# Small columns ahead of x, x in five parts, other engines for 1+scale and the own tokens' h

### What does this kernel compute?

```python
mod = silu(c) @ w_ada + b_ada
shift, scale, gate = jnp.split(mod, 3, axis=-1)
h = rms_norm(x, norm_g) * (1.0 + scale[:, None, :]) + shift[:, None, :]
proj = h @ w_in
x_lru, z_lru, q, k_cmp, v_cmp, k_slc, v_slc, k_win, v_win, gate_logits, z_nsa = split(proj)
y_lru = rms_norm(rg_lru(causal_conv(x_lru), ...), g_out_lru) * silu(z_lru)
y_nsa = rms_norm(nsa_branches(...), g_out_nsa) * silu(z_nsa)
return x + gate[:, None, :] * (concatenate([y_lru, y_nsa]) @ w_out)
```

### What was edited?

The loads of `c_row` and `cols` move from ScalarE's queue to the head of SyncE's, ahead of x, and x comes in five parts instead of four. VectorE adds more of the squares, so that TensorE sums three tiles instead of four. The product with 1+scale becomes a ScalarE operation (`row_scale`), and the own tokens' h is made on ScalarE block by block. On VectorE the reductions of block k stand right ahead of its normalisation, no longer one block ahead, and the low part of the first weight tile comes ahead of the first normalisation. Four warm-up matmuls instead of eight stand before `rs_mm` instead of behind it.

```diff
--- before.py
+++ after.py
@@ -66,7 +66,9 @@
 HI_SLOT = {0: 8, 3: 9}
 A_RAW, A_HL = 5, 3
 
-WARM = 8
+WARM = 4
+
+X_PARTS = ((0, 2), (2, 4), (4, 6), (6, 7), (7, 8))
 
 UNITS = 2 * PAIRS
 
@@ -195,7 +197,7 @@
 
     c_in, cols_in, late_in, bd_in, bg_in, xres_in, stored = [sem(n) for n in (
         "c_in", "cols_in", "late_in", "bd_in", "bg_in", "xres_in", "stored")]
-    x_in = [sem(f"x_in{n}") for n in range(4)]
+    x_in = [sem(f"x_in{n}") for n in range(len(X_PARTS))]
     w1_in = [sem(f"w1_in{w}") for w in range(2)]
     raw_in = {n: sem(f"raw_in{n}") for n in sorted({slots[0] for slots in ITEM_SLOTS if len(slots) == 1})}
     a_in = [sem(f"a_in{n}") for n in range(A_RAW)]
@@ -277,6 +279,7 @@
             eng.wait_ge(kv_mm, T)
         elif slot in (11, 12):
             eng.wait_ge(h_lo_ready, KC)
+            eng.wait_ge(own_ready, KC)
         elif slot in (4, 5):
             eng.wait_ge(a_lo_ready, KC)
         elif slot == 15:
@@ -293,8 +296,10 @@
         return dict(out=w_lo(p)[:], in0=raw_of(("w", p))[:].rearrange("p (k n) -> p k n", k=4), in1=w_hi(p)[:].bitcast(F32), op=ALU.subtract)
 
     def sync_program(sp):
-        for n in range(4):
-            sp.dma_start(xn[:, 2 * n:2 * n + 2, :], x_t[:, 2 * n:2 * n + 2, :]).then_inc(x_in[n], 16)
+        sp.dma_start(c_row[:], c_dram).then_inc(c_in, 16)
+        sp.dma_start(cols[:], cols_dram).then_inc(cols_in, 16)
+        for n, (k0, k1) in enumerate(X_PARTS):
+            sp.dma_start(xn[:, k0:k1, :], x_t[:, k0:k1, :]).then_inc(x_in[n], 16)
         for n, (kind, p) in enumerate(ITEMS):
             for slot in ITEM_SLOTS[n]:
                 slot_wait(sp, slot, (kind, p))
@@ -379,17 +384,23 @@
             item_wait(act, ("w", p))
             sc.activation(w_hi(p)[:], raw_of(("w", p))[:].rearrange("p (k n) -> p k n", k=4), ACT.Copy).then_inc(hi_done, 1)
 
-        act.dma_start(c_row[:], c_dram).then_inc(c_in, 16)
-        act.dma_start(cols[:], cols_dram).then_inc(cols_in, 16)
         act.wait_ge(cols_in, 16)
         sc.activation(c_t[:], c_col, ACT.Tanh, scale=0.5).then_inc(c_tanh, 1)
         act.wait_ge(c_mm, 1)
         sc.activation(c_b[:].rearrange("p (b n) -> p b n", b=2), ps[:, B_C[0]:B_C[0] + 2, :], ACT.Tanh, scale=0.5).then_inc(c_tanh, 1)
-        for n in range(4):
+        for n, (k0, k1) in enumerate(X_PARTS):
             act.wait_ge(x_in[n], 16)
-            if n >= 2:
-                act.wait_ge(x_sqsum, n - 1)
-            sc.activation(sq[n % 2][:], xn[:, 2 * n:2 * n + 2, :], ACT.Square).then_inc(x_sq, 1)
+            if n == 2:
+                act.wait_ge(x_sqsum, 1)
+            if n == 3:
+                act.wait_ge(x_sqsum, 2)
+            at = (0, 0, 0, 0, 1)[n]
+            sc.activation(sq[(0, 1, 0, 1, 1)[n]][:, at:at + k1 - k0], xn[:, k0:k1, :], ACT.Square).then_inc(x_sq, 1)
+
+        def row_scale(k):
+
+            act.wait_ge(mod_step, 2 * k + 1)
+            sc.activation(s1[:, k:k + 1], mod[:, k, 1:2], ACT.Identity, scale=ng_col[:, k:k + 1], bias=ng_col[:, k:k + 1]).then_inc(s1_ready, 1)
 
         def a_high(k):
             act.wait_ge(a_in[k % A_RAW], 16 * (k // A_RAW + 1))
@@ -403,16 +414,21 @@
         act.wait_ge(rs_root, 1)
         sc.activation(root[:], bank(B_SS)[:, 64:64 + T], ACT.Sqrt, scale=1.0 / D, bias=eps[:, 0:1]).then_inc(rs_root, 1)
         a_high(0)
+        row_scale(0)
         for k in range(KC):
 
             act.wait_ge(t_ready, k + 1)
+            act.wait_ge(mod_step, 2 * k + 2)
             sc.activation(h_hi[:, k, :], xn[:, k, :], ACT.Identity, bias=mod[:, k, 0:1]).then_inc(h_hi_ready, 1)
             if k + 1 < KC:
                 a_high(k + 1)
+            sc.activation(h_own[:, k, :], xn[:, k, S0:S], ACT.Identity, bias=mod[:, k, 0:1]).then_inc(own_ready, 1)
             if k < CT:
 
                 act.wait_ge(masks_ready, 1)
                 sc.activation(lru_h[:, k, :], keep[:], ACT.Copy, scale=cols_a[:, k, R_CB:R_CB + 1]).then_inc(cb_ready, 1)
+            if k + 1 < KC:
+                row_scale(k + 1)
         hi(PKV[0])
         hi(PKV[1])
         act.wait_ge(lam_ready, 1)
@@ -610,14 +626,19 @@
         link(v.tensor_scalar(slot_c[:], slot_c[:], first_sb, MASKED, ALU.is_lt, ALU.mult))
         v.tensor_scalar(valid[:], own_slot[:], first_sb, 2.0 * STRIDE - 1, ALU.subtract, ALU.is_ge).then_inc(masks_ready, 1)
         v.scalar_tensor_tensor(out=lam_abs[:], in0=lam, scalar=-1.0, in1=lam, op0=ALU.mult, op1=ALU.max).then_inc(lam_ready, 1)
-        for n in range(4):
-
-            dve.wait_ge(x_sq, n + 1)
-            v.tensor_tensor(sq_sum[:, n, :], sq[n % 2][:, 0, :], sq[n % 2][:, 1, :], ALU.add).then_inc(x_sqsum, 1)
         dve.wait_ge(c_tanh, 2)
         for b in range(2):
             cols_b2 = slice(b * 512, b * 512 + 512)
             v.scalar_tensor_tensor(out=c_b[:, cols_b2], in0=c_b[:, cols_b2], scalar=1.0, in1=bank(B_C[b]), op0=ALU.add, op1=ALU.mult).then_inc(cb_step, 1)
+        for n in range(2):
+            dve.wait_ge(x_sq, n + 1)
+            v.tensor_tensor(sq_sum[:, n, :], sq[n][:, 0, :], sq[n][:, 1, :], ALU.add).then_inc(x_sqsum, 1)
+        dve.wait_ge(x_sqsum, 2)
+        v.tensor_tensor(sq_sum[:, 0, :], sq_sum[:, 0, :], sq_sum[:, 1, :], ALU.add).then_inc(x_sqsum, 1)
+        dve.wait_ge(x_sq, 3)
+        link(v.tensor_tensor(sq_sum[:, 2, :], sq[0][:, 0, :], sq[0][:, 1, :], ALU.add))
+        dve.wait_ge(x_sq, 4)
+        v.tensor_tensor(sq_sum[:, 2, :], sq_sum[:, 2, :], sq[1][:, 0, :], ALU.add).then_inc(x_sqsum, 1)
 
         def modulate(k):
 
@@ -626,9 +647,6 @@
             for part in (1, 0):
                 v.tensor_tensor_reduce(out=r[:, part], in0=r[:, part], in1=c_b[:], scale=0.5, scalar=b_col[:, part, k:k + 1], op0=ALU.mult, op1=ALU.add,
                                        accum_out=mod[:, k, part:part + 1]).then_inc(mod_step, 1)
-            dve.wait_ge(mod_step, 2 * k + 1)
-            v.scalar_tensor_tensor(out=s1[:, k:k + 1], in0=mod[:, k, 1:2], scalar=1.0, in1=ng_col[:, k:k + 1],
-                                   op0=ALU.add, op1=ALU.mult).then_inc(s1_ready, 1)
 
         def normalise(k):
             dve.wait_ge(s1_ready, k + 1)
@@ -653,17 +671,15 @@
         link(v.reciprocal(root[:], root[:]))
         v.tensor_tensor(rs_diag[:], ident[:].unsqueeze(1).broadcast_to([P, T, P]), root[:].unsqueeze(2).broadcast_to([P, T, P]),
                         ALU.mult).then_inc(diag_ready, 1)
+        a_low(0)
+        dve.wait_ge(rs_mm, 1)
         for k in range(KC):
-            if k + 1 < KC:
-                modulate(k + 1)
-            if k == 0:
-                dve.wait_ge(rs_mm, 1)
+            if k:
+                modulate(k)
             normalise(k)
-            a_low(k)
+            if k:
+                a_low(k)
             h_low(k)
-        h_wait(dve, KC - 1)
-        dve.wait_ge(h_hi_ready, KC)
-        v.tensor_tensor(h_own[:], h_hi[:, :, S0:S].bitcast(F32), h_lo[:, :, S0:S].bitcast(F32), ALU.add).then_inc(own_ready, 1)
         for p in PKV:
             v.tensor_tensor(**low(dve, p)).then_inc(lo_done, 1)
 
@@ -974,12 +990,18 @@
             last = mm(bank(B_C[b]), ones[0:1, :], c_row[:, b * 512:b * 512 + 512], start=True, stop=True)
         last.then_inc(c_mm, 1)
 
-        for n in range(4):
-            pe.wait_ge(x_sqsum, n + 1)
+        for n in range(3):
+            if n == 2:
+                pe.wait_ge(x_sq, 5)
+            else:
+                pe.wait_ge(x_sqsum, 3 + n)
+            squares = (sq_sum[:, 0], sq_sum[:, 2], sq[1][:, 1])[n]
             for t in range(T):
-                last = mm(bank(B_SS)[:, 64 + t:65 + t], sq_sum[:, n, t * P:(t + 1) * P], ones[:, 0:1], start=(n == 0 and t == 0),
-                          stop=(n == 3 and t == T - 1))
+                last = mm(bank(B_SS)[:, 64 + t:65 + t], squares[:, t * P:(t + 1) * P], ones[:, 0:1], start=(n == 0 and t == 0),
+                          stop=(n == 2 and t == T - 1))
         last.then_inc(ss_mm, 1)
+        for _ in range(WARM):
+            mm(bank(B_X[0])[:, 0:P], ones[:], blocks[:], start=True, stop=True)
         pe.wait_ge(diag_ready, 1)
         mm(bank(B_RS), ones[:], rs_diag[:].rearrange("p t n -> p (t n)"), start=True, stop=True).then_inc(rs_mm, 1)
 
@@ -997,8 +1019,6 @@
             last.then_inc(a_done, 1)
 
 
-        for _ in range(WARM):
-            mm(bank(B_X[0])[:, 0:P], ones[:], blocks[:], start=True, stop=True)
         pe.wait_ge(cb_step, 2)
         for k in range(KC):
             phase_a(k)
@@ -1050,7 +1070,7 @@
                 kv_low(t, 0, s)
 
         pe.wait_ge(late_in, 32)
-        pe.wait_ge(own_ready, 1)
+        pe.wait_ge(own_ready, KC)
         for k in range(KC):
             rows = slice(k % 2 * OWN, k % 2 * OWN + OWN)
             last = mm(ps[rows, B_G24, 0:NG], h_own[:, k, :], w24[:, k, :], start=(k < 2), stop=(k >= KC - 2))
```

### What does the profiler show before the change?

How to read it: one execution, slowest core, us unless ns; L and a number is a source line. 1 busy time by engine, 2 the same in 40 slices (tenths; PEclk the granted TensorE clock), 3 DMA queues, 4 the chain that set the end, 5 groups by cost and what they waited for, 6 DMA issues and landing times.

```text
span 186.1 us, 2435 instructions; the slowest of 8 cores (180.2 to 186.1 us)
## 1 busy us (share of the span) xinstructions
PE 156.6 (84%) x896; PEld 114.6 (62%) x896; DVE 132.4 (71%) x300; ACT 74.4 (40%) x126; POOL 5.7 (3%) x20
## 2 busy tenths in 40 slices
PE   3439799999999999999999962995279999999940
PEld 1039497788888899496746841254267875794510
DVE  2069899999999899997880073054899992482594
ACT  2093244443378000016372476049942312336320
POOL 3000000000010330000000000000000000000000
PEclk9999999888888899999999997599555558999995
DMA  6999999999927999991000019974999620000002
GB/s 156 228 275 335 343 342 328 344 330 329 343 95 220 312 299 272 349 359 60 0 0 4 0 32 306 283 280 95 338 312 329 282 56 5 0 0 4 0 0 56
DMA packets 7247, 35.83 MB, mean 193 GB/s; under 512 B 1922, under 2 KB 2178, under 8 KB 3908
## 3 DMA queue, kind: packets, MB, share of 16 engines
q1 hardware_dynamic: 7090, 35.63, 59.5%
q10 hardware_dynamic: 146, 0.06, 0.2%
HBM read 35.42 MB, written 0.26 MB: 192 GB/s over the span
## 4 chain that ended last, share of the span: by engine, by line
PE 65%; DVE 11%; DMA 10%; ACT 7%; issue 4%; ACTq 0%; SPq 0%; DVEq 0%
PE ps L994 15%; PE ps L1013 6%; DMA raw<-w_p 5%; PE ps L1202 5%; PE ps L1024 4%; DMA cols_sb<-cols 4%; PE ps L1025 4%; PE ps L1034 4%; PE ps L1072 4%; PE ps L1102 4%; PE ps L980 4%; PE ps L1211 3%; PE ps L1191 3%; DVE raw L627 2%; DVE a_lo L642 1%
## 5 line engine op out<-in xcount | busy, mean ns | idle before, releaser
L994 PE MATMUL ps<-h_hl,a_hi 128*128 128x512 f32 x96 | 32.8, 426 | 0.4 <-DVE h_hl L647 0.2
L994 PEld LDWEIGHTS ps<-h_hl,a_hi 128*128 128x128 f32 x96 | 19.9, 210 | 5.2 <-issue 1.2
L994 PE MATMUL ps<-h_hl,a_lo 128*128 128x512 f32 x48 | 20.3, 423 | 0.0
L627 DVE CUSTOM_DVE_ANT_0 raw<-raw,c_b,cols_sb 128x1024 f32<-128x1024 f32 x16 | 19.9, 1280 | 0.0
L1013 PE MATMUL ps<-raw,h_own 128*64 128x512 f32 x48 | 15.3, 778 | 3.4 <-DMA raw<-w_p 3.4
L1024 PE MATMUL ps<-hi,h_hl 128*128 128x256 f32 x64 | 16.9, 302 | 0.0
L1025 PE MATMUL ps<-hi,h_hl 128*128 128x256 f32 x64 | 15.8, 286 | 0.0
L507 ACT ACTIVATE sc_sb<-sc_sb,negmax 128x512 f32<-128x512 f32 x8 | 5.7, 719 | 19.5 <-DVE negmax L880 19.5
L880 DVE CUSTOM_DVE_ANT_0 sc_sb<-ps,bias 128x512 f32<-128x512 f32 x8 | 5.5, 686 | 11.2 <-PE ps L1191 11.2
L409 ACT ACTIVATE h_hl<-xn,mod 128x512 fp32r<-128x512 f32 x8 | 5.8, 724 | 18.9 <-DVE xn L635 18.9
L1024 PEld LDWEIGHTS ps<-hi,h_hl 128*128 128x128 f32 x64 | 12.5, 195 | 0.9 <-issue 0.9
(11 more groups left out here) (225 smaller groups left out, 279.0 us busy)
## 6 DMA issues: line engine op xcount, KB each, us to landing
raw<-w_p SPq DMA_DIRECT2D x12, 1024.0 KB, 12.8
raw<-ada SPq DMA_DIRECT2D x8, 1024.0 KB, 14.6
w<-w SPq DMA_DIRECT2D x2, 2048.0 KB, 14.9
raw<-gate_w SPq DMA_DIRECT2D x4, 1024.0 KB, 12.6
a_raw<-w_a SPq DMA_DIRECT2D x8, 384.0 KB, 15.3
xn<-x_t SPq DMA_DIRECT2D x4, 512.0 KB, 8.4
bd<-w_rg SPq DMA_DIRECT2D x4, 64.0 KB, 7.9
x_res<-x_own SPq DMA_DIRECT2D x1, 256.0 KB, 3.5
```

Source lines behind the costliest of these rows:

```text
L627: v.tensor_tensor_reduce(out=r[:, part], in0=r[:, part], in1=c_b[:], scale=0.5, scalar=b_col[:, part, k:k + 1], op0=ALU.mult, op1=ALU.add, ...
L994: last = mm(dst, w[k % A_HL][:, cols], a[:, k, :], start=(k == 0 and n == 0), stop=(k == KC - 1 and n == 2))
```

### How long did it take before?

| | |
|---|---|
| two timed runs | 185.28 and 187.8 us, median 186.54 us |
| profiled execution, its time / its span on the slowest core | 187.93 us / 186.1 us |
| spans of the eight cores | 180.2 to 186.1 us |
| TensorE matmul busy | 156.6 us (84%), 896 matmuls |
| VectorE busy | 132.4 us (71%) |
| ScalarE busy | 74.4 us (40%) |
| chain that ended last | TensorE 65%, VectorE 11%, DMA 10%, ScalarE 7% |
| `phase_a` on TensorE (L994) | 32.8 + 20.3 us busy in two groups |
| reductions of `modulate` (L627) | 16 on VectorE, 1,280 ns each |
| sums of the squares on TensorE (L980) | 7.0 us busy, 5.4 us idle ahead of them |

### What was predicted before the run?

VectorE was taken to set the pace from the first block on. Its +2.2 us, less about 0.35 from the front and 0.79 of idle time, left +1.1: forecast 187.5 us, between 184.9 and 189.8, 0.82 for within 2%.

### Did it help?

Slower: a run takes 1.2% more time than it did.

The changed kernel takes 189.13 us in the median of 25 runs (187.29 to 191.76), the kernel before 186.93 us in the median of 24 (184.7 to 188.66): a ratio of 1.012, 95% interval 1.0081 to 1.0159. It is slower by 2.2 us, and that is clear of the noise though under 2%.

What follows compares the result with a forecast made beforehand.

Steps and rivals of the forecast that it cites:

- the reductions: On VectorE, the second block's two reductions, formerly run while the root was spread, now stand behind the first block: +2.4 us.
- The rise that it added up: Delay left for the key and value matmuls and all that follows on TensorE: +1.1 us.
- The front gives back only 0.1 to 0.6 us: Ahead of the first block: ready at 24.6 or 25.1 us against 25.18, though the root gains two microseconds.
- half a microsecond: In the front: the first weight tile may come this much later, making the first block ready at 25.1 us, not 24.6.
- VectorE needs 2.2 us more from the first low part of h to the split of the key and value weights: VectorE's block loop: reductions +2.4, 1+scale some -0.4 and ScalarE's own tokens' h +0.2, together +2.2 us.
- 1+scale off VectorE: In the block loop: the columns of 1+scale leave VectorE, 0.08 us each, some -0.4 over the blocks.
- the own tokens' h on ScalarE ahead of the weights' high part: On ScalarE, own tokens' h goes ahead of the weight's high part, for which VectorE waits: +0.2 us.
- VectorE's 0.79 us of idle time ahead of the copies of x_lru is used up first: After the blocks: VectorE's 0.79 us of waiting for TensorE absorbs part of the delay, leaving +1.1.
- TensorE pauses, and a lower clock costs 5 us: Key and value stage: ten microseconds at clock 0.50 after pauses would cost some 5 us more, ending near 192.5 us.

### Why the prediction of a slightly slower kernel held, and why it came out too small

The main cause is the place of the reductions on VectorE. VectorE computed the shift and scale of block k+1 ahead of block k's normalisation, and for the second block it did so while the root of the squares was spread. The change puts them behind the first block, where VectorE is the pace of the loop: the step from the seventh block to the eighth, which held no reductions before, grew from 2.20 to 4.61 us.

Two runs show it. With that order alone in the kernel before, the time rose from 197.52 to 201.75 us; with the old order put back into the changed kernel it was 198.21 us. In these runs some cores had a mean granted clock near 0.80 and the others near 0.92, and the cores near 0.80 set the time. Their mean span was 193.3 us in the kernel before, 196.2 with the new order alone, and 193.1 with the old order put back. On the cores near 0.92 1.3 us of the loss stayed with the old order back (181.4 us against 180.1).

The forecast named this order as the largest cost, at +2.4 us. Its direction and its range held (184.9 to 189.8 us around 187.5, measured 189.13, near the upper end). The rise that it added up, +1.1 us, was half of the measured +2.2. Its terms:

- *The front gives back only 0.1 to 0.6 us and not the two that the root of the squares gains, since the first weight tile comes no sooner.* The result held: the first low part of h is 0.19 us earlier. Two sizes on the way did not: ScalarE takes the root 1.2 us sooner (17.65 instead of 18.84 us in the mean), and the first weight tile's high part starts 0.84 us later, not half a microsecond. SyncE issues that tile at 5.93 instead of 4.50 us in the mean, behind three issues more in its queue (the two small loads and the fifth part of x). The Trainium skill (DMA: Bandwidth & Descriptors, "Issuing engines are not separate DMA queues") says that issuing from several engines saves only the sequencer's time; the trace shows such time, 1.43 us, lost with all of them on one engine. How much of the 0.84 us comes from it was not run alone.
- *VectorE needs 2.2 us more from the first low part of h to the split of the key and value weights.* Measured +2.61 (32.12 to 34.73 us in the mean). This is the first mis-sized term, though its three parts came as forecast: the reductions +2.41 (forecast +2.4), 1+scale off VectorE 0.07 in each of six blocks (-0.4), and the own tokens' h on ScalarE ahead of the weights' high part +0.24 (+0.2). What the forecast left out, +0.4 in the mean, are waits in the first two blocks. There ScalarE waits 1.34 and 1.36 us for weight tiles (slowest core) and makes 1+scale behind them, VectorE waits 0.15 and 0.17 us for it, and these two blocks take 4.84 and 4.88 us instead of the later 4.62. With the new order alone the stretch grew by 3.35 us, because the product with 1+scale then stands on VectorE right ahead of its reader; moving that product and the own tokens' h to ScalarE gives back 0.74 with everything else of the change in place.
- *VectorE's 0.79 us of idle time ahead of the copies of x_lru is used up first.* It was used up, but two of the eight cores had only 0.19 and the mean was 0.63, so the key and value matmuls start 1.81 us later and not 1.1. The delay that is left goes with TensorE's clock: on the last chip of the experiments the changed kernel's six cores with a granted clock of 1.00 in the blocks waited 2.76 to 2.80 us for the copies, and the two at 0.86 only 0.30 and 1.00 us.
- *TensorE pauses, and a lower clock costs 5 us*, the way to a slower end that the forecast described but left out of its sum. The mechanism came, at a small part of that price: behind a pause of 2.43 us on the slowest core the granted clock was 0.51 for 3.5 us. Three of the eight cores fell so, and the work from the first key or value matmul to the matmul on q grew from 22.34 to 23.01 us in the mean of all eight, by 0.67. The Trainium skill (TensorE: Matmul & The Clock Gate, "HAM oscillation — how this bites in real kernels") describes bursts of matmuls that start slow behind each wait. The trace agrees in part: the matmuls followed each other by 0.21 us instead of 0.12, but only from 1.4 us into the burst, and on five of eight cores the clock did not fall to that level.

Together: -0.19 + 2.61 - 0.63 = +1.8 us at the start of the key and value matmuls, +0.7 of clock behind it, +2.5 us at 108 us. That the whole of this reaches the end is not shown, and for the clock's share it is shown in part only. Five matmuls that nothing reads, put ahead of the wait, kept the clock up, and this work was some 1.4 us shorter on cores near 0.92. Those cores then ended 1.6 us sooner in the mean (184.0 and 182.4 us over 22 and 20 cores, which scatter by 2.7 and 1.9 us). The time was no lower (199.83 us with these matmuls, 198.8 without), as the cores near 0.80 set it and did not gain. On the chip of the result, where the mean granted clock of a core was 0.86 to 0.92, these matmuls were not tried.

### What carries over to other kernels?

Work done one block ahead costs nothing where its engine would wait anyway: before moving it behind the wait, ask what the engine will do in the wait instead, and whether that engine sets the pace afterwards. A road that is shortened (here the root of the squares) gives only as much as the next thing to arrive allows (here the first weight tile). When an engine's slack ahead of a handover is used up, price the delay and also the clock of the engine that is now made to pause.

### What did the runs show of the hardware?

- The same pause does not always cost the clock. Of six cores at a granted clock of 1.00 that all stood idle for 2.76 to 2.80 us, five fell to 0.50 and took 23.2 to 23.3 us for the next stretch, and one stayed at 1.00 and took 21.80. Of eight cores at 0.81 that stood idle for 1.90 to 1.92 us, six fell to 0.50 and two stayed at 0.81.
- TensorE's clock also fell behind the 2.9 us pause ahead of the first block on the slowest core: 0.55 from 24.9 to 28.6 us. It did no harm that shows: TensorE began its last matmul of the blocks at 62.0 us and then waited 2.43 us for VectorE.
- A small VectorE product costs 0.08 us from start to start when another instruction follows that does not read it, and 0.19 when the next one does and waits for it; on ScalarE the same product takes 0.37 us.
